# All eight row transposes of the next expert tile moved behind the activation row's transposes

### What is the reference?

```python
def hier_moe(h, wg, bg, we, be, w1, w3, w2):
    ...
    order = jnp.argsort(flat_e)
    tok = order // TOP_K
    sizes = jnp.bincount(flat_e, length=N_EXPERTS).astype(jnp.int32)
    xs = hf[tok]
    a = lax.ragged_dot(xs, w1, sizes)
    b = lax.ragged_dot(xs, w3, sizes)
    o = lax.ragged_dot(jax.nn.silu(a) * b, w2, sizes)
    o = o * wts.reshape(-1)[order][:, None].astype(o.dtype)
    y = jnp.zeros_like(hf).at[tok].add(o)
    return y.reshape(bsz, seq, d)
```

### What does the change do?

The four transposes that stood between the input products and the transposes of h go behind those, so that all eight stand there in a row, ahead of the output product. The wait for the gathered rows goes with them. No instruction is added or removed.

```diff
                     last.then_inc(ab, 1)
-                pe.wait_ge(x_ld, 16 * t + 32)
-                turn_x(0, 4)
                 for k in range(KF):
                     if k % 2 == 0:
                         pe.wait_ge(hh, 2 * t + 3 + k // 2)
                     last = pe.transpose(pH[:, k // 2, (k % 2) * P:(k % 2 + 1) * P], h[:, k * P:(k + 1) * P], ident[:])
                 last.then_inc(ht_psum, 1)
-                turn_x(4, KD).then_inc(xt_psum, 1)
+                pe.wait_ge(x_ld, 16 * t + 32)
+                turn_x(0, KD).then_inc(xt_psum, 1)
                 for n in range(2):
```

### What does the profiler show before the change?

How to read it: one execution, slowest core, us unless ns; L and a number is a source line. 1 busy time by engine, 2 the same in 40 slices (tenths; PEclk the granted TensorE clock), 3 DMA queues, 4 the chain that set the end, 5 groups by cost and what they waited for, 6 DMA issues and landing times. The chain is left out here.

```text
span 7771.2 us, 91042 instructions
## 1 busy us (share of the span) xinstructions
PE 6592.6 (85%) x30641; PEld 5268.5 (68%) x30642; DVE 3530.8 (45%) x4743; ACT 2071.3 (27%) x3024; POOL 780.5 (10%) x929
## 2 busy tenths in 40 slices
PE   6988887999968999999943999997992999999960
PEld 2776675888826777777733888886771777777750
DVE  4436664333324544545456333334443444455535
ACT  1113433222203333333223111111111323334322
POOL 0002220000030000000032000000003000000013
PEclk8999998999989999999965999998995999999985
DMA  6221112222245554555488222223332445555558
GB/s 190 84 73 39 56 46 98 87 78 84 76 138 197 190 184 151 203 190 190 151 285 282 78 95 96 81 81 129 130 122 71 176 159 182 178 206 210 205 194 281
DMA packets 574890, 1116.06 MB, mean 144 GB/s; under 512 B 78004, under 2 KB 188596, under 8 KB 573780
## 3 DMA queue, kind: packets, MB, share of 16 engines
q1 hardware_dynamic: 458488, 828.52, 30.8%
q0 software_dynamic: 60384, 185.89, 7.1%
q10 hardware_dynamic: 55936, 100.67, 3.4%
HBM read 847.34 MB, written 267.60 MB: 143 GB/s over the span
## 5 line engine op out<-in xcount | busy, mean ns | idle before, releaser
L1582 DVE TENSOR_TENSOR m_w_lo<-m_w_raw,m_w_hi 128x2048 fp32r<-128x2048 f32 x256 | 575.1, 2288 | 234.8 <-ACT m_w_hi L1520 234.8
L127 PE MATMUL conv_p<-conv_x_lo,conv_w_hi 128*128 128x512 f32 x1536 | 598.4, 390 | 30.9 <-DVE conv_x_lo L1946 30.9
L128 PE MATMUL conv_p<-conv_x_hi,conv_w_lo 128*128 128x512 f32 x1536 | 598.2, 389 | 0.0
L129 PE MATMUL conv_p<-conv_x_hi,conv_w_hi 128*128 128x512 f32 x1536 | 598.2, 389 | 0.0
L1520 ACT ACTIVATE m_w_hi<-m_w_raw 128x2048 fp32r<-128x2048 f32 x256 | 477.8, 1914 | 388.9 <-DVE m_o L1615 386.5
L1497 PE MATMUL m_pO<-m_w_lo,m_hT_hi 128*128 128x512 f32 x1280 | 536.5, 419 | 18.0
L1497 PE MATMUL m_pO<-m_w_hi,m_hT_hi 128*128 128x512 f32 x1280 | 519.9, 406 | 0.0
L1589 DVE TENSOR_TENSOR m_w_lo<-m_w_raw,m_w_hi 128x1024 fp32r<-128x1024 f32 x256 | 302.1, 1222 | 463.6 <-ACT m_w_hi L1527 463.6
L127 PE MATMUL m_pA<-m_w_lo,m_xT_hi 128*128 128x512 f32 x1280 | 500.5, 391 | 11.2 <-DVE m_w_lo L1582 11.2
L128 PE MATMUL m_pA<-m_w_hi,m_xT_lo 128*128 128x512 f32 x1280 | 499.8, 390 | 0.0
L129 PE MATMUL m_pA<-m_w_hi,m_xT_hi 128*128 128x512 f32 x1280 | 499.6, 390 | 0.0
(11 more groups left out here) (316 smaller groups left out, 12350.4 us busy)
## 6 DMA issues: line engine op xcount, KB each, us to landing
m_w_raw<-in_moe_w_dram SPq DMA_DIRECT2D x512, 512.0 KB, 10.9
m_w_raw<-in_moe_w_dram SPq DMA_DIRECT2D x128, 1024.0 KB
expert_rows<-m_o ACTq DMA_DIRECT2D x160, 512.0 KB, 3.0
conv_x_raw<-hnT SPq DMA_DIRECT2D x32, 2048.0 KB, 9.4
mod_w<-in_ada_w_dram SPq DMA_DIRECT2D x24, 2048.0 KB, 7.8
c_x<-x SPq DMA_DIRECT2D x64, 512.0 KB, 5.7
a_x<-in_x_dram SPq DMA_DIRECT2D x32, 512.0 KB, 3.6
u<-a_stage POOLq DMA_DIRECT2D x4, 4096.0 KB, 19.2
```

Source lines behind the costliest of these rows:

```text
L127: pe.matmul(out, lh, rl, start=start, stop=False)
L128: pe.matmul(out, ll, rh, start=False, stop=False)
L129: return pe.matmul(out, lh, rh, start=False, stop=stop)
L1582: dve.tensor_tensor(W13[s][1][:, :, c, :], W13[s][0][:, :, c, :], W13[s][2][:, :, c, :].bitcast(F32), ALU.subtract).then_inc(w13_lo, 1)
```

### How long did it take before?

| | |
|---|---|
| time, median of 3 runs | 7754.6 us (7753.38 to 7762.58) |
| the profiled execution's own time | 7772.71 us |
| its span | 7771.2 us, 91042 instructions |
| PE (matmul) busy | 6592.6 us, 85% |
| PEld (weight load) busy | 5268.5 us, 68% |
| DVE busy | 3530.8 us, 45% |
| ACT busy | 2071.3 us, 27% |
| 1,280 transposes of rows in the loop and 16 ahead of it (L1469), mean of one | 282 ns |
| 640 transposes of h (L1487), mean of one | 308 ns |

### What was expected?

The prediction took TensorE to set the pace in the expert stage: 0.13 us times 160 tiles gave 21 us, taken as 22 with some added waits, so 7777 us, range 7764 to 7794 us.

### Faster or slower?

The kernel now needs 0.6% more time.

| | before | after |
|---|---|---|
| median time | 7758.6 us (4 runs) | 7806.9 us (4 runs, 7796.35 to 7810.61) |
| ratio, 95% interval | | 1.006 (1.0042 to 1.0077) |
| profiled execution: its time, span | 7772.71, 7771.2 us | 7796.35, 7794.8 us |
| the two expert stages in it | 3125.5 us | 3171.1 us (+45.6) |
| mean granted clock of the timed runs (the first kernel's: 13 runs beside an experiment) | 0.921 to 0.923 | 0.919 to 0.920 |

The kernel became slower by 0.6%, 48 us on the medians. The two spans differ by less (23.6 us) because the profiled execution of the kernel before reached its first expert matmul at 2352.3 us and that of after at 2336.6; the expert stages, from the first input matmul to the last output matmul of each, hold the whole loss.

A forecast was written before the change was run, and what follows sets the result against it.

The forecast's parts named there:

- h comes when it comes: In TensorE's first stop, before the transposes of h: taking four transposes out wins nothing; 139.0 us was already idle.
- four more transposes behind those of h fill the second stop: Before the output product: four more transposes take about 0.47 us, 0.34 fills the gap, 0.13 a tile remains, 21 us.
- emptying the first stop costs nothing: Before the transposes of h: without the four transposes only the idle time grows, by about half a microsecond, at no cost.

### Why was the prediction wrong?

The direction was right, the size was not: 48 us measured, 22 forecast, and the time lies above the range. Only about 12 us of the loss came in the way that was forecast; the larger part came through the clock, which the forecast did not have. In each tile TensorE stops twice: after the input products until VectorE has made h, the experts' inner activation (the first stop), and after the transposes of h until hT_hi, their rounded high part, is there (the second). "A tile at the low clock" is one in which the stretch from the last transpose of h to the second matmul of the output product pO is over 12% longer than at full clock. Point by point:

- That h comes when it comes, whatever stands in the first stop: right. From the last input matmul to the first transpose of h the tiles took 272.1 us before and 275.0 after, though four transposes less stood there.
- That four more transposes behind those of h fill the second stop, where TensorE's loads paused for 0.34 us ahead of the output product, and reach past it by 0.13 us a tile, 21 us in all: right in kind, too large. The output product came 0.074 us later in each tile at full clock, 12 us in 160. The eight loads take 0.91 us together, 0.44 and not 0.47 more than the four, and the first load of the output product starts 0.03 us before the last of them is through: 0.44 - 0.34 - 0.03 = 0.07.
- That emptying the first stop costs nothing, since only its idle time grows, by about half a microsecond: the step that failed. The idle time grew as forecast, from 139.0 to 212.9 us or 0.46 us a tile, but it was not free. In 62 tiles, the first of nearly every expert, the stop is long, because h waits there for DVE to split W2. Behind such a stop TensorE's granted clock is often 0.50, 1.2 GHz instead of 2.4. With four transposes in the stop 28 tiles ran at the low clock, without them 44, and each of these held eight transposes instead of four: the stretch up to the second output matmul was 0.87 us longer there, against 0.32. That is 38 us against 9. With the rest of the first half of the output product counted in, the low clock cost 68 us against 40.

So the main cause of the measured loss is the low clock behind the emptied stop: 30 us of the 45.6 that the expert stages lost in the profile, beside 12 us for the order. Putting four transposes whose output is not used back into the stop, with the eight left where the change put them, brought the time from 7807 to 7772 us and the tiles at the low clock from 44 to 27. Taking the four out of the kernel before without putting them anywhere made it slower, 7773 us beside 7760, with 157.0 us at the low clock, as after the change, where the kernel before has 105.8. An empty stop alone costs 13.5 us by this, eight behind a filled one 15, both together 48. Of the surplus of about 20 us the profiled executions show 8: the low clock, 157.0 us in both kernels with an empty stop, cost 60 us with four transposes behind those of h and 68 with eight. The rest of the surplus is open.

The trace of the kernel before held the warning. The view of one line's instructions (minimum, median and maximum ns of one) shows it:

```profile
L1497 PEld LDWEIGHTS m_pO<-m_w_lo,m_hT_hi x1280: 186/188/334, 2368.4 to 7514.7; 128*128 128x128 f32 x183
```

A weight load of the output product that mostly takes 188 ns takes up to 334: at the low clock, behind the long stops. A total of idle time, 139.0 us in 160 waits, hides that 62 of the waits hold 122.4 us of it.

The Trainium skill, page "TensorE: Matmul & The Clock Gate", section "Part 1: The HAM clock gate", says that the throttled state is the default and that activity releases it. The traces here agree: with eight transposes behind those of h, 44, 27 and 0 tiles ran at the low clock with 0, 4 and 16 transposes in the first stop.

### What carries over to other kernels?

The idle time of a long stop was not free on TensorE here: work put into a long stop kept the clock up in more of the tiles (27 at the low clock instead of 44), and what stands right behind the stop is what paid when it fell. Before work is moved out of a stop, read the longest waits and not their mean, and look at the granted clock behind them; then count how many instructions will stand there. Where the long stops have a cause of their own (here VectorE's split of W2 ahead of h), a shorter stop can be worth more than its own length: the kernel that moved four of the eight transposes into the middle of the output product lost 75 us there, but h came 85 us sooner in all, the low clock cost about 40 us less, and the kernel was 48 us faster than the one before.

### What did the runs show that was not expected?

- Useless work paid: 640 transposes put into the emptied stop of the changed kernel made it 35 us faster, and 640 left out of the kernel before made it 13.5 us slower.
- Transposes in the stop can hold the clock: with sixteen of them there the granted clock was 1.00 over both expert stages. The Trainium skill, page "TensorE: Matmul & The Clock Gate", section "Part 4: PE-mode transpose", says that the full clock does not engage for transpose mode, which does not count as busy in the same way. In these runs four float32 transposes in a stop already took the tiles at the low clock from 44 to 27, and sixteen took them to none; the measurement decides for this kernel.
- The low clock nearly doubled the time of the 128-column transposes: the loads of eight took 1.72 us at 1.2 GHz and 0.91 at 2.4.
